# A two-layer hybrid transformer in one program: the mixer's steps in a new order, with several steps divided

### What does this kernel compute?

```python
def hybrid_mixer(h, w_in, ...):
    (da_q, da_k, da_v, sb_q, sb_k, sb_v, gd_q, gd_k, gd_v, gd_z, gd_a, gd_b, gates) = jnp.split(h @ w_in, cuts, axis=-1)
    o_a = diff_attention(da_q, da_k, da_v, lam, da_subln, lam_init, cos, sin)
    o_b = stick_breaking_attention(sb_q, sb_k, sb_v)
    o_c = gated_deltanet(gd_q, gd_k, gd_v, gd_z, gd_a, gd_b, gd_conv, gd_a_log, gd_dt_bias, gd_norm)
    g_a, g_b, g_c = jnp.split(jax.nn.sigmoid(gates), 3, axis=-1)
    merged = g_a * (o_a @ w_br_a) + g_b * (o_b @ w_br_b) + g_c * (o_c @ w_br_c)
    return merged @ w_out
```

### Which lines change?

- The list has a new order. Gate a's halves now lie between the end of the differential attention and the inverse; branch a's product fills the levels of the inverse; the halves of gates b and c fill the scan and the stick-breaking attention; branch b is merged last in place of branch c.
- Steps are divided: the convolution's taps (`conv_`) and its silu (`cvs_`), the transposes of q and k and that of v (`gd_tk2`), the last two products of the scan (`scan4`), the deltanet's norm (`gd_nm2`), and on VectorE the stick-breaking logs (`sb_lg`) now stand apart from the scores.
- GpSimd, not ScalarE, starts the 16 transfers of L's blocks, in its own queue, after the power for `gd_dec`.
- The zeros come from extra columns of the constants in DRAM, not from an SBUF tile; the large load of constants starts at `gd_q#1`; ScalarE no longer waits for the zeros at the end of `gate_b1`.
- The differential softmax masks only the last 128 columns, in PSUM; the maximum and the exp read PSUM; the second softmax is scaled by -lambda times the ratio of the two sums and added in one instruction per head, and the division by the first sum is done where `da_pv` is copied out.
- At the start of layer 0 the norm comes ahead of the splitting of the first halves.

```diff
--- before
+++ after
@@ -77,15 +77,15 @@
-STEPS = """norm_mix norm_mix_T gd_q*4 gd_k*1 conv_q gd_k*3 gd_v*1 conv_k gd_v*3 ab da_q*1 conv_v zero0 ab_T da_q*1 gates da_q*2
-da_k*4 zero1 gd_tok sb_q*1 gd_gate gd_sq sb_q*2 gd_dec sb_q*1 sb_k*1 gd_scl sb_k*1 zero2 sb_k*2 gd_T1 gd_scl2 da_v*1 gd_T2 da_v*1 da_T
-da_v*1 gd_LA1 zero3 da_v*1 gd_LA2 l_out sb_v*1 da_sc0 sb_v*2 da_sm0 sb_v*1 da_pT0 l_back zero4 gd_z*1 da_pv0 gd_z*1 da_sc1 gd_z*2
-gate_b0*1 da_sm1 zero5 gate_b0*2 da_pT1 gate_b0*1 da_pv1 da_norm gate_b1*1 sub_0 gate_b1*1 da_nm2 sub_1 gate_b1*1 da_out
-gate_b1*1 sub_2 inv_init gate_a0*1 inv_u gate_a0*1 inv_m0 gate_a0*1 z_gate inv_t0 gate_a0*1 inv_m1 gate_a1*1 inv_t1 gate_a1*1 inv_m2
-gate_a1*1 inv_t2 gate_a1*1 br_a.0*1
-scan1 br_a.0*1 br_a.1*2 sb_sc0 scan2 gate_c0*1 sb_ex0 gate_c0*1 scan3 gate_c0*1 sb_pT0 sb_pv0 gd_norm gate_c0*1 sb_sc1 gate_c1*3 sb_ex1
-gd_out gate_c1*1 sb_pT1 sb_pv1 br_b.0*2 norm_mem br_b.1*2 br_c.0*2 br_c.1*2 out0*2 norm_mem_T out0*2 out1*4
-norm_x x_k*3 norm_x_T x_k*1 x_q*4 x_v*1 x_sc0 x_sc1 x_v*2 x_pT0 x_v*1 x_pT1 x_pv0 x_pv1 x_o.0*2 x_o.1*2
+STEPS = """norm_mix norm_mix_T gd_q*4 gd_k*1 conv_q gd_k*2 cvs_q gd_k*1 gd_v*1 conv_k gd_v*2 cvs_k gd_v*1 da_q*1 conv_v ab da_q*2
+cvs_v ab_T da_q*1 gates da_k*4 gd_tok sb_q*1 gd_tk2 gd_gate gd_sq sb_q*2 gd_dec sb_q*1 sb_k*1 gd_scl sb_k*3 gd_T1 gd_scl2 da_v*1
+gd_T2 da_v*1 da_T da_v*1 gd_LA1 da_v*1 gd_LA2 sb_v*1 da_sc0 sb_v*2 da_sm0 sb_v*1 da_pT0 gd_z*1 da_pv0 gd_z*1 da_sc1 sub_0 gd_z*1
+da_sm1 gd_z*1 gate_a0*1 sub_1 gate_a0*1 da_pT1 gate_a0*1 da_pv1 da_norm gate_a0*1 da_nm2 sub_2 gate_a1*1 inv_init da_out gate_a1*1
+zero0 inv_u gate_a1*1 inv_m0 zero1 gate_a1*1 z_gate inv_t0 br_a.0*1 zero2 inv_m1 br_a.0*1 inv_t1 br_a.1*1 zero3 inv_m2 br_a.1*1
+inv_t2 gate_b0*1 sb_sc0 scan1 zero4 gate_b0*1 sb_lg0 scan2 gate_b0*1 sb_ex0 gate_b0*1 sb_pT0 scan3 sb_pv0 zero5 gate_b1*1 sb_sc1
+scan4 gate_b1*1 gd_norm gate_b1*1 gd_nm2 sb_lg1 gate_b1*1 gate_c0*2 gd_out gate_c0*2 gate_c1*2 sb_ex1 gate_c1*2 sb_pT1 br_c.0*1 sb_pv1 br_c.0*1
+br_c.1*2 norm_mem br_b.0*2 br_b.1*2 out0*2 norm_mem_T out0*2 out1*4
+norm_x x_k*3 norm_x_T x_k*1 x_q*4 x_sc0 x_sc1 x_v*4 x_pT0 x_pT1 x_pv0 x_pv1 x_o.0*2 x_o.1*2
@@ -105,7 +105,7 @@
...
 assert all(_next[u] == UNITS[u][2] // 2 for u in UNITS)
-ONCE = "gd_k#3"
+ONCE = "gd_v#3"
@@ -885,6 +884,7 @@
...
                         last.then_inc(sem("scan_done"), 1)
+                    elif s == "scan4":
@@ -957,7 +957,6 @@
...
-            nc.gpsimd.memset(zeros, 0.0).then_inc(sem("zeros_ready"), 1)
@@ -981,6 +980,16 @@
...
                     .then_inc(sem("pow_out"), 1)
+                if s == "gd_dec":
+                    pool.wait_ge(sem("l_ready"), layer + 1)
+                    for blk in range(P // SUB):
+                        q = slice(blk * SUB, (blk + 1) * SUB)
+                        pool.dma_start(l_rows[blk], v3(l_, 8)[q, :, q]).then_inc(sem("l_moved"), 16)
+                    pool.wait_ge(sem("l_moved"), 16 * (P // SUB) * (2 * layer + 1))
+                    for blk in range(P // SUB):
+                        pool.dma_start(l_blocks[blk * SUB:(blk + 1) * SUB, :],
+                                       l_rows[blk].rearrange("r h s -> (r h s)").partition_broadcast(SUB)).then_inc(sem("l_moved"), 16)
@@ -1045,6 +1054,9 @@
...
                     copy(dst[:, j * 1024:(j + 1) * 1024], pb(4 + 2 * j, 2)).then_inc(sem("norm_hi"), 1)
+                if i == 0:
+                    for h in range(1, AHEAD):
+                        split(h)
@@ -1169,19 +1181,19 @@
...
                         if layer == 0:
-                            act.wait_ge(sem("x_in"), 16)
-                            act.dma_start(const[:, N_FIRST:], t["const"][:, N_FIRST:]).then_inc(sem("const_in"), 16)
                             norm_squares(layer, s)
-                        for h in range(AHEAD):
+                        for h in range(AHEAD if layer else 1):
...
                         split(h)
+                    if s == "gd_q#1" and layer == 0:
+                        act.dma_start(const[:, N_FIRST:], t["const"][:, N_FIRST:N_CONST]).then_inc(sem("const_in"), 16)
...
-                        act.wait_ge(sem("zeros_ready"), 1)
+                        zeros = t["const"][:, N_CONST:]
@@ -1192,11 +1204,7 @@
...
                             act.dma_start(expert_rows[0:P, :], zeros).then_inc(sem("y_stored"), 16)
-                    if u == "gate_b1" and end and layer == 0:
-                        act.wait_ge(sem("zeroed"), 16 * 6)
-                        act.wait_ge(sem("y_stored"), 16)
-                    if end and u[:4] == "br_c":
+                    if end and u[:4] == "br_b":
@@ -1229,15 +1237,15 @@
...
                         small_out(layer)
-                    elif s[:5] == "conv_":
-                        part = "qkv".index(s[5])
+                    elif s[:4] == "cvs_":
+                        part = "qkv".index(s[4])
...
                         f(scratch, conv_out[:, part * 1024:(part + 1) * 1024], ACT.Sigmoid).then_inc(sem("conv_sig"), 1)
-                    elif s == "gd_tok":
-                        for part in range(3):
+                    elif s in ("gd_tok", "gd_tk2"):
+                        for part in (0, 1) if s == "gd_tok" else (2,):
@@ -1267,17 +1275,6 @@
...
                         copy(l_, pb(4, 2)).then_inc(sem("l_ready"), 1)
-                    elif s == "l_out":
-                        act.wait_ge(sem("l_ready"), layer + 1)
-                        for blk in range(P // SUB):
-                            q = slice(blk * SUB, (blk + 1) * SUB)
-                            act.dma_start(l_rows[blk], v3(l_, 8)[q, :, q]).then_inc(sem("l_moved"), 16)
-                    elif s == "l_back":
-                        act.wait_ge(sem("l_moved"), 16 * (P // SUB) * (2 * layer + 1))
-                        for blk in range(P // SUB):
-                            act.dma_start(l_blocks[blk * SUB:(blk + 1) * SUB, :],
-                                          l_rows[blk].rearrange("r h s -> (r h s)").partition_broadcast(SUB)).then_inc(sem("l_moved"), 16)
@@ -1287,10 +1284,12 @@
...
                         wd = (i + 1) * P
-                        act.wait_ge(sem("da_max"), NB * layer + i + 1)
                         for j in range(8):
+                            if j % 4 == 0:
+                                act.wait_ge(sem("da_max"), 2 * (NB * layer + i) + j // 4 + 1)
                             p = W23[:, j * wd:(j + 1) * wd]
-                            last = f(p, p, ACT.Exp, bias=s16b[:, 1, j:j + 1], accum_out=s16b[:, 2, j:j + 1])
+                            score = pb(4 + j // 4 * 2, 2)[:, j % 4 * SEQ:j % 4 * SEQ + wd]
+                            last = f(p, score, ACT.Exp, bias=s16b[:, 1, j:j + 1], accum_out=s16b[:, 2, j:j + 1])
@@ -1418,15 +1417,12 @@
             def norm(layer, s):
-                if s == "norm_mix" and layer == 0:
-                    norm_scale(layer, s, lambda: split(0)).then_inc(sem("xn_ready"), 1)
-                    for h in range(1, AHEAD):
-                        split(h)
-                else:
-                    norm_scale(layer, s).then_inc(sem("xn_ready"), 1)
+                norm_scale(layer, s).then_inc(sem("xn_ready"), 1)
...
                 i = 4 * layer + NORM_NO[s]
+                if i == 0:
+                    split(0)
@@ -1461,6 +1459,9 @@
...
                 last.then_inc(sem("conv_taps"), 1)
+            def conv_silu(layer, part):
+                n = 3 * layer + part
@@ -1625,7 +1626,7 @@
...
                                 last = tt(dst, dst, gate, ALU.add)
-                                if u[3] == "c":
+                                if u[3] == "b":
@@ -1649,6 +1650,8 @@
...
                         conv(layer, "qkv".index(s[5]))
+                    elif s[:4] == "cvs_":
+                        conv_silu(layer, "qkv".index(s[4]))
@@ -1734,27 +1737,34 @@
...
                         dve.wait_ge(sem("da_scores"), n)
+                        scores = [v3(pb(4 + 2 * half, 2), 4)[:, :, 0:wd] for half in range(2)]
                         for half in range(2):
-                            last = tt(v3(W23[:, half * 4 * wd:(half + 1) * 4 * wd], 4), v3(pb(4 + 2 * half, 2), 4)[:, :, 0:wd],
-                                      rep(c("causal", SEQ - wd, SEQ), 4), ALU.add)
+                            own = scores[half][:, :, i * P:]
+                            last = tt(own, own, rep(c("causal", P, SEQ), 4), ALU.add)
                         step(last)
-                        p8 = v3(W23[:, 0:8 * wd], 8)
-                        step(v.tensor_reduce(s16b[:, 0, 0:8], p8, X, ALU.max))
-                        v.tensor_scalar(s16b[:, 1, 0:8], s16b[:, 0, 0:8], -1.0, None, ALU.mult).then_inc(sem("da_max"), 1)
+                        for half in range(2):
+                            q = slice(4 * half, 4 * half + 4)
+                            step(v.tensor_reduce(s16b[:, 0, q], scores[half], X, ALU.max))
```

(33 more changed lines are left out.)

### What does the profiler show before the change?

The page is one execution under the profiler, slowest core; times in us unless marked ns, Lnnn a source line. Parts: engine busy times, 40 slices in busy tenths (PEclk is TensorE's granted clock), DMA queues, the critical chain, the costliest instruction groups (busy, mean ns, idle before and its releaser), DMA issues.

```text
span 2078.3 us, 26889 instructions
## 1 busy us (share of the span) xinstructions
PE 1909.6 (92%) x10394; PEld 1651.0 (79%) x10394; DVE 1483.7 (71%) x1225; ACT 1208.7 (58%) x1048; POOL 37.8 (2%) x36
## 2 busy tenths in 40 slices
PE   6998989979996998999969999999999999999994
PEld 5887988868886887988858888888888888888883
DVE  4856566545444856667538888888888888888884
ACT  4544354533433544354527777777777777777772
POOL 1000000000000000000010000000000000000000
PEclk9999999989998998999989999999999999999997
DMA  6767335466533445335449999999999999999992
GB/s 205 257 240 213 110 115 171 130 200 206 182 121 102 161 125 140 105 116 168 133 172 387 388 365 390 350 395 367 381 384 360 390 357 394 359 389 376 363 391 108
DMA packets 242608, 533.45 MB, mean 257 GB/s; under 512 B 12948, under 2 KB 35704, under 8 KB 242152
## 3 DMA queue, kind: packets, MB, share of 16 engines
q1 hardware_dynamic: 232352, 502.83, 68.3%
q10 hardware_dynamic: 8760, 25.05, 3.7%
q0 software_dynamic: 1424, 4.56, 0.7%
HBM read 509.72 MB, written 22.68 MB: 256 GB/s over the span
## 4 chain that ended last, share of the span: by engine, by line
PE 77%; DVE 10%; ACT 5%; issue 5%; DMA 2%; POOL 0%; ACTq 0%; SPq 0%; DVEq 0%; POOLq 0%
PE psum L489 23%; PE psum L491 23%; PE psum L490 23%; PE psum L482 4%; PE psum L485 3%; DVE work_r L1389 3%; DVE work L1389 3%; ACT work_r L1004 2%; ACT work L1001 1%; DMA work<-in_w_in_dram 1%; DVE work L1460 1%; ACT work L1004 1%; DVE work L1411 0%; DVE inv_part L1389 0%; DVE work L1781 0%
## 5 line engine op out<-in xcount | busy, mean ns | idle before, releaser
L1389 DVE TENSOR_TENSOR work_r<-work,work_r 128x2048 fp32r<-128x2048 f32 (+1 forms) x569 | 1080.5, 1914 | 363.8 <-ACT work_r L1004 362.3
L1004 ACT ACTIVATE work_r<-work 128x2048 fp32r<-128x2048 f32 (+1 forms) x573 | 917.4, 1610 | 363.4 <-PE psum L491 298.8
L489 PE MATMUL psum<-work_r,work_r 128*128 128x512 f32 (+1 forms) x2920 | 1054.7, 361 | 31.7 <-DVE work_r L1389 18.2
L491 PE MATMUL psum<-work_r,work_r 128*128 128x512 f32 (+1 forms) x2920 | 1038.1, 355 | 0.0
L490 PE MATMUL psum<-work_r,work_r 128*128 128x512 f32 (+1 forms) x2920 | 1037.7, 355 | 0.0
L489 PEld LDWEIGHTS psum<-work_r,work_r 128*128 128x128 f32 x2920 | 561.8, 192 | 115.2 <-issue 20.7
L491 PEld LDWEIGHTS psum<-work_r,work_r 128*128 128x128 f32 x2920 | 560.4, 192 | 76.8
L490 PEld LDWEIGHTS psum<-work_r,work_r 128*128 128x128 f32 x2920 | 561.6, 192 | 71.2
L485 PE MATMUL psum<-const,work 128*128 128x128 f32 x730 | 109.8, 295 | 88.2 <-DVE work L1411 41.6
L485 PEld LDWEIGHTS psum<-const,work 128*128 128x128 f32 x730 | 93.7, 152 | 105.5 <-DVE work L1389 38.1
L1004 ACT ACTIVATE work_r<-psum 128x512 fp32r<-128x512 f32 (+1 forms) x100 | 69.5, 700 | 92.8 <-PE psum L485 73.2
(11 more groups left out here) (131 smaller groups left out, 423.0 us busy)
## 6 DMA issues: line engine op xcount, KB each, us to landing
work<-in_w_gate_exp_dram SPq DMA_DIRECT2D x112, 1024.0 KB, 7.3
work<-in_w_up_exp_dram SPq DMA_DIRECT2D x112, 1024.0 KB, 7.8
work<-in_w_down_exp_dram SPq DMA_DIRECT2D x112, 1024.0 KB, 7.1
work<-in_w_in_dram SPq DMA_DIRECT2D x128, 512.0 KB, 4.3
work<-in_w_gate_dense_dram SPq DMA_DIRECT2D x22, 512.0 KB, 4.0
work<-in_w_up_dense_dram SPq DMA_DIRECT2D x22, 512.0 KB, 5.0
work<-in_w_down_dense_dram SPq DMA_DIRECT2D x11, 1024.0 KB, 5.1
token_rows<-work ACTq DMA_DIRECT2D x3, 3072.0 KB, 12.6
```

Of the source, the lines that this page charges most:

```text
L489: nc.tensor.matmul(o, a[0], b[0], start=first, stop=False, skip_group_check=not check)
L491: return nc.tensor.matmul(o, a[1], b[0], start=False, stop=last, skip_group_check=not check)
L1004: return nc.scalar.activation(o, i, ACT.Copy)
L1389: return v.tensor_tensor(o, a, b, op)
```

### How fast was the old version?

| | |
|---|---|
| time, median of 3 | 2083.4 us (2080.4 to 2083.72) |
| profiled execution | 2079.89 us, span 2078.3 us |
| mean granted clock of TensorE | 0.965 |
| TensorE (PE) busy | 1909.6 us, 92% |
| VectorE (DVE) busy | 1483.7 us, 71% |
| ScalarE (ACT) busy | 1208.7 us, 58% |
| GpSimd (POOL) busy | 37.8 us, 2% |

### What did the forecast say?

TensorE was taken to bound both mixers, except where chains of small steps outlast the halves beside them. Idle time (8 us) and clock (2 us) in each layer give 20 us, the start 5: 2083.4 - 25 = 2058 us, range 2040 to 2076.

### Did it help?

Faster: a run takes 3.0% less time than it did.

The kernel after takes 2020.5 us (median of 4 runs, 2018.65 to 2021.0) beside 2083.6 us of the kernel before (median of 4): the ratio is 0.9699, with a 95% interval of 0.9682 to 0.9715, or 63 us less. The profiled execution took 2018.65 us, with a span of 2017.0 us.

What follows compares the result with a forecast made beforehand.

Steps and rivals of the forecast that it cites:

- TensorE's idle time bounds the gain: Both mixers: TensorE bounds them, so the change can win only its idle time and lost clock, some 37 us per layer.
- a third of TensorE's idle time, 8 us per layer: Middle of each mixer, softmax through stick-breaking: a third of 25 us idle comes back, 8 us in each layer.
- only 2 us of the clock's 12 per layer: Same stretches of each mixer: the lowered granted clock withholds about 12 us; 2 us of it comes back in each layer.
- DMA issues lie off TensorE's path: Masks, DMA issues and zeros elsewhere were said to lie off TensorE's path; no gain was counted for them.
- late blocks of L were the main risk: L's blocks from GpSimd's queue: over 40 us there makes TensorE starve 15 us per layer, about 2090 us; slower 0.09.
- the start would bring 5 us: Start of layer 0: with the norm ahead of VectorE's splits, the first product should come some 5 us earlier than 24.5 us.

### Why the prediction had the direction right and the size wrong

**The main cause of the measured outcome.** TensorE's long waits in the middle of both mixers went: in layer 1 its idle time between the differential scores and the output product fell from 24.9 to 10.5 us, and its granted clock rose from 0.92 to 1.00, so that the same matmuls kept it busy 11.7 us less; layer 0 is nearly the same. That made the stretch 25.4 and 26.2 us shorter in the two layers, 52 of the 63 us. Two things did it in nearly equal parts. With the new order and the new start, but with the old softmax and with ScalarE starting the 16 small transfers of L's blocks as before, the kernel took 2047.2 us, 33 us less than before, of which some 7 us are the start's; with the new softmax and GpSimd starting those transfers, in the old order, it took 2054.3 us (26 us less). By the measured ratio the kernel after takes 2017.3 or 2017.0 us beside the runs told here; each figure is good to some 4 us.

**That TensorE's idle time bounds the gain: right.** The number of matmuls did not change, and the account by stretches closes with the start and with the waits.

**That a third of TensorE's idle time, 8 us per layer, would come back: the mis-sized term.** It was 14.5 us per layer. The third rested on nothing but caution; the rows offered a chain to walk. The step that was never walked is the softmax on VectorE. Of its second block, twice as wide as the first, the old form needs 15.2 us from mask to probabilities and the new one 10.9, with the same other work of VectorE in between. With the old softmax put back alone the kernel took 2039.9 us instead of 2017.3, and its second block made TensorE wait 3.8 us where the new one makes it wait for nothing.

**That only 2 us of the clock's 12 per layer would come back: the other mis-sized term.** 10.7 and 11.7 us of busy time went in the two layers. The prediction treated the clock and the idle time as two independent losses. Before, the waits of 7.5, 3.6 and 4.1 us were followed by stretches at half the clock (1.2 of 2.4 GHz); with the first down to 1.7 us and the others gone the granted clock read 1.00 over the whole 174 us of both layers. The Trainium skill, page "TensorE: Matmul & The Clock Gate", section "HAM oscillation — how this bites in real kernels", tells of a kernel in which TensorE falls back to its lower clock at each wait for data; the trace agrees with it for the long waits, with the 0.92 and 1.00 above, though these were waits for VectorE and ScalarE. The length of a wait alone does not tell what the clock does: in the kernel before, the waits of 1.9 and 2.4 us ahead of `da_out` (the differential attention's output) and `inv_u` (the first step of the inverse's levels) were followed by the lower clock too, while in the kernel after the waits there are longer, 2.9 us each, and it did not fall. The kernel before around the three waits of 1.9, 2.4 and 4.1 us (busy us of PE, PEld, DVE, ACT and POOL, each with its instructions, then granted clock, DMA share, GB/s):

```profile
833.30:838.30 5.00, 3.75 (x19) 3.75 (x20) 4.66 (x13) 1.84 (x2) 0.00 (x0) 0.66 0.36 105
843.30:848.30 5.00, 2.89 (x14) 2.92 (x15) 3.10 (x3) 0.91 (x1) 0.00 (x0) 0.67 0.20 70
937.30:947.50 10.20, 7.87 (x35) 7.60 (x36) 2.18 (x3) 2.36 (x3) 0.00 (x0) 0.51 0.50 170
```

**That DMA issues lie off TensorE's path, a term put at nothing: wrong.** ScalarE walks its list in order. Before, its first eight issues of L's blocks took 5.2 us (0.65 us each) at the very point where a weight half had to be split ahead of the first softmax; VectorE waited for that split, the masks for VectorE, the exps for the masks, and TensorE for the probabilities. ScalarE's timeline in layer 0 of the kernel before (start us, us, what, idle before):

```profile
142.79 5.24 ACTq L1274 DMA_DIRECT2D l_rows<-conv_in  x8
148.14 1.06 ACT L1004 ACTIVATE work_r<-work 128x1024 fp32r<-128x1024 f32 x1 [5.37 <-issue]
```

With ScalarE issuing all 16 again, and nothing else undone, the kernel took 2028.2 us instead of 2017.3, and TensorE's wait there rose from 1.7 to 6.0 us. ScalarE was 58% busy on the page, and issues are not counted as busy. The Trainium skill, page "DMA: Bandwidth & Descriptors", section "Rules for kernel authors", says that spreading DMAs over SyncE, ScalarE and GpSimd does not help bandwidth, "it only saves sequencer issue time"; here that alone was worth 10.9 us.

**That late blocks of L were the main risk: it did not happen.** GpSimd's 16 issues and the trip through DRAM ran from 136.1 us, the last issue ending at 146.6 us, and a block took 5.2 us to land. VectorE came to `sub_0` after 160 us. The risk asked for over 40 us for that trip; the numbers at hand (0.65 us per issue, 1.9 and 6.8 us to land) give 19 us, less than half of that, so it should not have held the gain down.

**That the start would bring 5 us: the size about right, the reading behind it in part wrong.** The first product came 6.7 us earlier, and with the old start put back alone the kernel took 2025.6 us instead of 2017.0. The prediction took the weight half that landed at 21.0 us for the first one, which VectorE split ahead of the norm. It was the fourth. The first was split at 13.5 us and held the norm's scaling back to 14.7 us (10.3 us in the kernel after); the splits of three more, the last of them of the half that landed at 21.0 us, stood ahead of the low part of the normed input, which the first product needs (from 23.3 us, now from 16.6). So the norm's scaling did not wait for that half, but its low part did. The later load of constants was not tried apart from the order of these steps. The norm's gain, on which the new start hangs, took 9.0 us to land instead of 9.2.

**The order.** With the old softmax and ScalarE's transfers in both, the new order kept the middle stretch of layer 1 at 188.1 us against 200.5. Comparing those two traces with about 2.9 us (an estimate, the time of one half of a weight product) allowed for each half that moved, some 10 of the 12 us lie behind the start of the inverse's levels (`inv_u`), where waits of 9.4 us before became 2.9. Which of the moved and divided steps did it was not tried one by one, and the narrower masks of the stick-breaking logs came with them. What exactly ended the 4.1 us wait ahead of `sb_pv1`, the last product of the stick-breaking attention, is not fully settled. Putting its transposes and that product side by side again and the exp one half nearer, in the new order, brought back only 1.6 us of it (2022.8 us instead of 2017.0, a difference that the intervals of the two do not bear out). In the old trace ScalarE had, between those transposes and the copy that followed them, the deltanet's output, a split, a table load of 1.28 us and an eviction (a copy out of PSUM) to work off. In the new order only an eviction was left. That this crowd made up the rest was read from the traces and not tried by itself.

The softmax is worth 22.6 us and the transfers 10.9 us when each is undone alone, 29.9 us when both are. The 3.6 us between the sum and the pair lie within the intervals of the runs, so it is not shown that the two overlap.

### What carries over to other kernels?

Walk the chain behind each of the few longest waits of the bounding engine link by link, and count in it what an engine issues as well as what it computes: five microseconds of DMA issues on an engine that is 58% busy can stand on the path. Where one wait of several microseconds is followed by a stretch at half the clock, price both together, and price a shorter chain at its widest block, not at its first. When a new order leaves nothing beside a link, look at what else stands in the queue of the engine that serves it before adding work between.

### What was not expected of the hardware?

A stretch at half the clock can cost nothing. Between `da_out` and `inv_u` of layer 1 the kernel with the old start and the kernel after do the same work; busy time by windows (busy us of PE, PEld, DVE, ACT and POOL, each with its instructions, then granted clock, DMA share, GB/s), first the kernel with the old start, then the kernel after:

```profile
789.20:796.00 6.80, 6.62 (x32) 6.41 (x32) 6.46 (x15) 2.06 (x2) 0.00 (x0) 0.56 0.26 80
```

```profile
781.80:788.60 6.80, 3.95 (x32) 3.75 (x32) 6.46 (x15) 2.06 (x2) 0.00 (x0) 1.00 0.28 87
```

Both come behind a wait of 2.9 us. In one the clock then fell to half (0.56 over the window), in the other it did not, and both took 6.80 us: VectorE was busy for 6.46 of them and set the pace, and the slower TensorE only used up the wait that followed (0.2 us instead of 2.9). So the same wait may or may not be followed by the lower clock, and the lower clock cost nothing in this stretch, as TensorE was not the engine that the others waited for.

GpSimd issued these small transfers no slower than ScalarE: eight in 4.24 us against eight in 5.24 us, with 2.3 against 1.9 us to landing for the blocks that go out and 5.2 against 6.8 us for those that come back.
